# Turning the shares ahead of the scores in the woven attentions

## What was changed

In `attend` of TensorE, the block that turns the shares of step s-2, with its waits, stands ahead of the block that makes the scores of step s. The streams of the other engines stay as they were.

```diff
                 for s in range(steps):
+                    j = s - 2
+                    if 0 <= j < n:
+                        pe.wait_ge(at_n, U + j + 1)
+                        if U + j:
+                            pe.wait_ge(at_pt, U + j)
+                        for a, lo, to in pgs[j]["turn"]:
+                            mm = nc.tensor.transpose(pt[a][:, to:to + PART], PB[:, j % 2, a, lo:lo + PART], ident)
+                        mm.then_inc(at_t, 1)
                     if s < n:
                         if s and "read" in pgs[s - 1]:
                             pe.wait_ge(cs_r, pgs[s - 1]["read"])
...
                         pgs[s]["scores"]()
-                    j = s - 2
-                    if 0 <= j < n:
-                        pe.wait_ge(at_n, U + j + 1)
-                        if U + j:
-                            pe.wait_ge(at_pt, U + j)
-                        for a, lo, to in pgs[j]["turn"]:
-                            mm = nc.tensor.transpose(pt[a][:, to:to + PART], PB[:, j % 2, a, lo:lo + PART], ident)
-                        mm.then_inc(at_t, 1)
                     yield
                     mix(s - 2)
                     yield
```

## The program it belongs to

```python
def block(i):                       # da: scores, softmax, difference, values
    s = jnp.einsum('bqhcd,bkhcd->bhcqk', qb, k).astype(jnp.float32) * scale
    s = jnp.where(kpos[None, :] <= qpos[:, None], s, NEG_INF)
    p = jax.nn.softmax(s, axis=-1)
    a = p[:, :, 0] - lam * p[:, :, 1]
    return jnp.einsum('bhqk,bkhe->bqhe', a.astype(v.dtype), v)
...
def win_block(i):                   # ns, one of its three branches
    s = jnp.einsum('bqgjd,bkgd->bqgjk', qb, kb).astype(jnp.float32) * scale
    s = jnp.where(mask[None, :, None, None, :], s, NEG_INF)
    p = jax.nn.softmax(s, axis=-1)
    return jnp.einsum('bqgjk,bkgd->bqgjd', p.astype(dt), vb)
...
merged = jax.nn.sigmoid(g_a) * (y_da @ w_proj_da) + jax.nn.sigmoid(g_b) * (y_ns @ w_proj_nsa)
```

## Baseline

| what | value |
|---|---|
| time, median of 3 runs | 2107.25 us |
| lowest to highest | 2107.22 to 2108.46 us |
| the profiled execution's own time | 2108.07 us |
| its span in the trace | 2106.2 us |
| TensorE matmul busy | 2091.1 us, 99% |
| VectorE busy | 1405.5 us, 67% |
| ScalarE busy | 1058.7 us, 50% |
| mean granted clock of TensorE | 0.999 of full speed |
| TensorE's share of the chain that ended last | 95% |

### Its profile

How to read it: one execution, slowest core, us unless ns; L and a number is a source line. 1 busy time by engine, 2 the same in 40 slices (tenths; PEclk the granted TensorE clock), 3 DMA queues, 4 the chain that set the end, 5 groups by cost and what they waited for, 6 DMA issues and landing times.

```text
span 2106.2 us, 33481 instructions
## 1 busy us (share of the span) xinstructions
PE 2091.1 (99%) x13420; PEld 1818.9 (86%) x13420; DVE 1405.5 (67%) x2347; ACT 1058.7 (50%) x1772; POOL 51.9 (2%) x68
## 2 busy tenths in 40 slices
PE   9999999999999999999999999999999999999999
PEld 7888988888998988999988888887777888899997
DVE  4664663467764767688856677757887357678874
ACT  6664545544533543464543565546777234345454
POOL 0000000000000011110100000000000000000000
PEclk9999999999999999999999999999999999999999
DMA  5222522156355366875543522321011233345432
GB/s 192 61 81 61 191 90 80 40 150 190 109 162 153 88 164 171 232 208 156 153 128 112 171 86 81 101 85 52 27 51 36 85 100 94 107 124 158 131 92 79
DMA packets 210828, 243.85 MB, mean 116 GB/s; under 512 B 9953, under 2 KB 193394, under 8 KB 210162
## 3 DMA queue, kind: packets, MB, share of 16 engines
q1 hardware_dynamic: 199410, 208.15, 31.3%
q0 software_dynamic: 11264, 33.56, 7.4%
HBM read 232.77 MB, written 35.65 MB: 127 GB/s over the span
## 4 chain that ended last, share of the span: by engine, by line
PE 95%; DVE 2%; ACT 1%; DMA 1%; issue 1%; SPq 0%; DVEq 0%; ACTq 0%
PE lin L986 19%; PE lin L988 19%; PE lin L987 19%; PE turned L1087 3%; PE score L1561 3%; PE mix L1561 3%; PE score L1562 3%; PE mix L1562 3%; PE mix L1563 3%; PE score L1563 3%; PE mix L1196 2%; PE score L1810 1%; PE score L1182 1%; PE turned L1561 1%; PE turned L1562 1%; PE turned L1563 1%
## 5 line engine op out<-in xcount | busy, mean ns | idle before, releaser
L986 PE MATMUL lin<-xh,wh 128*128 128x512 f32 (+1 forms) x968 | 382.4, 395 | 1.0 <-DVE wl L2852 0.6
L988 PE MATMUL lin<-xh,wl 128*128 128x512 f32 (+1 forms) x968 | 370.0, 382 | 0.0
L987 PE MATMUL lin<-xl,wh 128*128 128x512 f32 (+1 forms) x968 | 368.9, 381 | 0.0
L986 PE MATMUL lin<-ah,wh 128*128 128x512 f32 x724 | 283.5, 392 | 0.2 <-DVE h L2907 0.2
L988 PE MATMUL lin<-ah,wl 128*128 128x512 f32 x724 | 281.1, 388 | 0.0
L987 PE MATMUL lin<-al,wh 128*128 128x512 f32 x724 | 281.0, 388 | 0.0
L2846 DVE TENSOR_TENSOR wl<-raw,wh 128x2048 fp32r<-128x2048 f32 x77 | 176.5, 2292 | 116.2 <-ACT wh L1907 116.2
L986 PEld LDWEIGHTS lin<-xh,wh 128*128 128x128 f32 x968 | 182.2, 188 | 41.4 <-issue 9.2
L988 PEld LDWEIGHTS lin<-xh,wl 128*128 128x128 f32 x968 | 182.0, 188 | 36.4
L987 PEld LDWEIGHTS lin<-xl,wh 128*128 128x128 f32 x968 | 182.5, 189 | 32.4 <-issue 1.0
L1907 ACT ACTIVATE wh<-raw 128x2048 fp32r<-128x2048 f32 x77 | 146.8, 1907 | 94.1 <-PE lin L988 82.6
(11 more groups left out here) (567 smaller groups left out, 4743.6 us busy)
## 6 DMA issues: line engine op xcount, KB each, us to landing
raw<-in_w_in_dram SPq DMA_DIRECT2D x38, 1024.0 KB, 5.3
raw<-in_ffn_w_dram SPq DMA_DIRECT2D x46, 512.0 KB, 4.5
raw<-in_mlp_w_dram SPq DMA_DIRECT2D x20, 1024.0 KB, 5.2
raw<-in_ffn_w_dram SPq DMA_DIRECT2D x20, 1024.0 KB, 5.3
up_sums_ffn<-in_ffn_w_dram POOLq DMA_DIRECT2D x32, 512.0 KB, 5.5
down_sums_ffn<-in_ffn_w_dram POOLq DMA_DIRECT2D x24, 512.0 KB, 5.8
raw<-in_xattn_wkv_dram SPq DMA_DIRECT2D x8, 1024.0 KB, 5.3
raw<-in_w_out_dram SPq DMA_DIRECT2D x8, 1024.0 KB, 5.1
```

The source lines that it names most:

```text
L986: nc.tensor.matmul(o, w[0], x[0], start=first, stop=False)
L987: nc.tensor.matmul(o, w[0], x[1], start=False, stop=False)
L988: return nc.tensor.matmul(o, w[1], x[0], start=False, stop=last)
```

## A guess before measuring

TensorE, busy for 99% of the span, was taken to bound the kernel. Waits of 17 + 2 us, seams 5 us, less 4 us given back, made 20 us, trimmed to 15: 2122 us, range 2108 to 2140.

## On the chip

Change in run time: +1.4%.

| | before | after |
|---|---|---|
| time, median | 2107.49 us (4 runs) | 2136.42 us (4 runs) |
| ratio | | 1.0139, 95% interval 1.0126 to 1.0152 |
| span of the profiled execution | 2106.2 us | 2134.7 us |
| VectorE busy | 1405.5 us | 1407.0 us |
| ScalarE busy | 1058.7 us | 1064.9 us |

The kernel became 28.9 us slower. The instructions are the same 33481, and the other engines have the same work.

A forecast was written before the change was run, and what follows sets the result against it.

The forecast's parts named there:

- the price of the order: TensorE's queue: seams, 5 us in 54 steps, less up to 4 us that the earlier turning gives back; 1 us forecast.
- The trim: Whole sum: 20 us trimmed to 15, as a wait in one step leaves room in the next.
- The wait per step: TensorE waiting for the division: 0.3 to 0.5 us in each of 44 sparse steps, 13 to 22 us; others at most 2.
- The seams: 64-row scores get a full-height neighbour on both sides: about 0.1 us at one more seam in 54 steps, 5 us.
- What comes back: Mix's wait for ScalarE's copy of the turned shares: earlier turning gives back up to 4 us.
- The strongest way to the other side: Division stays ahead in nearly all steps, seams free, mix no longer waits for the copy: about 2102 us; chance of faster 0.09.

## Review

### Why the prediction was right or wrong

The direction was right, and so were the two causes, a wait for the division and the order of TensorE's work. The size was half of what came: 15 us were forecast, 28.9 us measured, and 2136.4 us lies within the range. The term that failed most is the price of the order, seams less what the earlier turning gives back: 1 us forecast, 8.9 us measured. The trim of 5 us failed too.

**Main cause.** TensorE waits for VectorE's division before it can turn the shares. With a constant tile turned in place of the shares and no wait for the division, the changed kernel took 2114.2 us in place of 2136.4 us; the same edit took only 2.0 us off the kernel before. So 20.1 us of the loss are this wait and what it brings, some 3.0 us of it a halved clock of TensorE after two of the longest waits, and the order of TensorE's work alone costs 8.9 us. The division is late because it stands behind the maxima in VectorE's queue: with the division put before the maxima, all other work kept, the changed kernel took 2120.5 us and no wait of a matmul for the division was left.

**The wait per step: right in sum, and partly by luck.** The prediction had 0.3 to 0.5 us in each of the 44 steps of the sparse attention, 13 to 22 us, and at most 2 us for the other attentions. Between first and last scores the sparse attention lost 234.7 - 215.3 = 19.4 us to the wait (after against the constant tile), against 1.9 us before, and the differential attention 155.7 - 153.5 = 2.2 us. But the waits are not spread like that. Against the run with the constant tile 21 of the 44 steps are longer by 0.19 to 0.47 us, 7.4 us in all. Three steps behind the scores of the compressed branch are longer by 2.6 us each, as VectorE works 3.57 us on those scores before the division, and two steps after them by 1.5 us each, with the clock of TensorE granted at half speed. The forecast had no term for these, some 10.7 us; too many steps at its price made up for them.

**The trim: wrong.** The prediction took 5 us off its sum of 20, "as a wait in one step leaves room in the next". In a row of short steps it does not. A late turning makes the scores late, late scores make the maxima late, and behind these the division is late again: at 1570.05 us the turning is 0.34 us late in a row of like steps, with VectorE idle for 2.23 us afterwards. Only about 1.4 us came back, a wait of the compressed branch's mixing that the run with the constant tile has and the changed kernel has not. VectorE can use its idle time once it divides before it takes the maxima, as the run shows with the division ahead of the maxima: 2120.5 us, and no matmul waited for the division.

**The seams: too small.** A seam is a change of the tiling that TensorE works on. The prediction counted one more a step at 0.1 us, 5 us in 54 steps, although its own rows showed 0.17 us. It gave as the reason that the 64-row scores get a neighbour of full height on both sides. They had that before, between the mixing on 128*64 and the turning on 128*128. What is new is that these two now meet, so that the changes of tiling grow from three to four. The turning takes 0.82 us ahead of the dense chunk and 1.03 us ahead of the scores, and a whole step is longer by 0.20 to 0.21 us: twice the price forecast, though in the sparse attention only 28 of 43 steps showed it. The Trainium skill, TensorEngine Tiling (Array Packing), Key Properties, says that changing the tiling mode, and not just the tile, drains TensorE. These traces agree: about 0.2 us a step where the number of changes grows from three to four (fox and most steps of the sparse attention), 0.05 us where it stays at two in the differential attention, and 0.00 us where it stays the same in a step with the compressed branch's scores.

**What comes back: too large.** The prediction granted 4 us for ScalarE's copy being ready in time, though the waits that it quoted for that came to 1.3 us in all. They fell to 0.3 us. Seams less what comes back was 1 us forecast and 8.9 us measured, 1.1 us of it a wait of the compressed branch's mixing for VectorE.

The sum: 19 (waits) + 1 (order, net) - 5 (trim) = 15 forecast; 20.14 + 8.94 = 29.08 measured, against the 2107.34 us of the kernel before beside these runs. Of the 14 us that were missing, 8 are the seams with what comes back, 5 the trim and 1 the waits.

**The strongest way to the other side** was that the division keeps ahead and seams are free, about 2102 us. Even with the wait taken away the order costs 8.9 us, so that way was closed by the order alone.

What was not separated: the turning is due sooner by the length of the scores, and the maxima begin later by the length of the turning. Both take from the same room, and no run did one without the other.

### What to carry to other kernels

In a software pipeline over several engines, count for each wait the room between the release of its first link and the moment it is due, and lay the other engines' work of that room beside it: in a short step of the sparse attention 2.60 us of room had to hold 2.78 us of VectorE's work, and since the chain was closed, a wait came back in each such step. Count the odd steps apart: three steps behind other work on VectorE cost as much (7.7 us) as 21 common ones (7.4 us). The order of one engine's queue is chosen together with that of the others: maxima before division suits scores first, division before maxima suits turning first. The mixed pairs took 2118.4 and 2136.4 us, the matched ones 2107.3 and 2120.5 us. And on an engine that is busy for 99% of the span, look at the tiling of neighbours: the order alone, mostly one more change of tiling in a step, was 8.9 us.

### What the runs showed of the hardware that was not expected

A switch from eight 128x128 transposes to 64*128 scores costs TensorE 0.21 us against going on in 128*128 (1.03 against 0.82 us). It stands in the profile as "issue" ahead of weight loads and not as a wait for another engine. A row of the costliest groups of the page after (line, engine, operation, count, then busy time, mean ns, idle time before and what ended most of it):

```profile
L986 PEld LDWEIGHTS lin<-xh,wh 128*128 128x128 f32 x968 | 182.3, 188 | 60.9 <-issue 25.8
```

In the kernel before the idle time was 41.4 us, and 9.2 us of it issue. That growth is the scores' place right ahead of the dense chunk. The row is not the price of the order, as other rows fell in turn: with the constant tile, "issue" ahead of the dense chunk's first load grew from 11.4 to 29.5 us when the turning went first, and ahead of the turning it fell from 19.7 to 8.2 us.

The granted clock of TensorE was 0.50 of full speed from 1481 to 1483 us and from 1600 to 1603 us, after TensorE had stood without a matmul for 2.4 us. A third gap of that length had no such effect. Each time some 1.5 us were lost beyond the wait. The four runs of the changed kernel have a mean granted clock of 0.996 to 0.998, the five with the constant tile 1.000.

The matmul busy time of TensorE grew, from 2091.1 to 2105.0 us, without an instruction more; the share of 99% stayed as it was, so it told nothing of the 28.9 us.
